# A decoder step on one core: sample attention in four column groups of TensorE, and the dilated groups' outputs combined beside it through DRAM

### What does this kernel compute?

```python
# sample tokens: q (8 sequences, 8 new tokens, 8 heads, 64), keys = cache + new, for each dilation group g
sc = einsum('nsgrd,nskgd->nsgrk', qg, kg) * (hd ** -0.5)
pexp, m, l = _masked_softmax_parts(sc, valid)        # then pexp @ v, unnormalised
# all tokens: the three groups are put together by their softmax denominators
wts = exp(m_all - m_all.max(0))
num = sum(wts[..., None] * outs);  den = sum(wts * ls);  out_a = num / den
y, h_last = s5_scan(u, ...);  zb = gelu(y)
out_b = zb * sigmoid(zb @ w_glu + b_glu)
mix = concatenate([out_a, out_b]) @ w_out_ab
```

### What does the change do?

Scores: the queries of a head pair and of both sequences lie in 32 columns (16 for each b), so four head pairs fill four column groups, each with its own 32 partitions of the result. The two sequences accumulate, zeros in the other's columns. Both key buffers are released at the end of the pair. Outputs: the turned probabilities of a column group (32 columns) are stationary, the values move (128 columns), the result has the 32 rows of a head pair; ACT copies it into `so`, PE turns it with two transposes, and DVE takes it. `kv_used` is still given after each b, `spv_mm` after the transposes.

The combination moves: `combine(2z)` and `combine(2z+1)` stand in DVE's stream between `pair_softmax` of pair z+1 and `pair_taken` of pair z. Their exponentials stand on ACT behind the copy into `so`. SP stores each tile `c_acc` to the new DRAM tensor `mix`, loads the next `og` tile, and after `y_mm` reads `mix` back whole. The transposes of the tiles stand on PE between the four units of the gated unit.

```diff
@@ PE, pair_scores
-                    rows = slice(64 * b, 64 * b + 64)
-                    def score(out, g, keys):
-                        for j in range(4):
-                            mm = pe.matmul(out, QB[:, g, j * 64:j * 64 + 64], keys[j], start=j == 0, stop=j == 3)
...
+                for n in range(6):
+                    g = n % 3
+                    bank, first, width = (0, P + 64 * g, 64) if n < 3 else (g, 0, SEEN[g])
+                    for b in range(2):
+                        for j in range(4):
+                            keys = KSN[:, 4 * g + j, :] if n < 3 else KK[g][b][:, j, :]
+                            mm = pe.matmul(psum[32 * j:32 * j + 32, bank, first:first + width], QB[:, g, b, 32 * j:32 * j + 32], keys,
+                                           start=b == 0, stop=b == 1)
+                        if n == 5:
+                            mm.then_inc(ss_mm, 1)
@@ PE, pair_outputs
-                    for j in range(4):
-                        out = psum[:, 6, b * 64 + j * 16:b * 64 + j * 16 + 16]
...
-                        for n in range(9):
-                            mm = pe.matmul(out, vb[:, n, j * P:(j + 1) * P], PT[:, 3 + n, cols], start=False, stop=n == 8)
+                    for n in range(12):
+                        rows = slice(0, 64 if n < 3 else P)
+                        for j in range(4):
+                            v = VSN[0:64, n, j * P:(j + 1) * P] if n < 3 else vb[:, n - 3, j * P:(j + 1) * P]
+                            mm = pe.matmul(psum[32 * j:32 * j + 32, 6, b * P:b * P + P], PT[rows, n, 32 * j:32 * j + 32], v,
+                                           start=n == 0, stop=n == 11)
                     mm.then_inc(kv_used, 1)
+                pe.wait_ge(so_made, som.add())
+                for b in range(2):
+                    mm = pe.transpose(psum[:, 6, 256 + b * P:256 + b * P + P], so[:, b * P:b * P + P], ident[:, :])
+                mm.then_inc(spv_mm, 1)
@@ ACT, sample attention
+            pair_exp()
+            for z in range(4):
+                pair_probs_turned()
+                if z < 3:
+                    pair_exp()
+                act.wait_ge(kv_used, kvu.add(2))
+                act.activation(so[:, :], psum[:, 6, 0:256], ACT.Copy).then_inc(so_made, 1)
+                for b in range(2):
+                    act.wait_ge(w_dif, n_sc.add())
+                    act.activation(c_w[...], c_w[...], ACT.Exp).then_inc(w_exp, 1)
@@ DVE, sample attention
+            for z in range(4):
+                if z < 3:
+                    pair_queries(z + 1)
+                    pair_softmax()
+                combine(2 * z)
+                combine(2 * z + 1)
                 pair_taken(z)
@@ SP, sample attention
+            def mixed(t):
+                sp.wait_ge(comb_made, t + 1)
+                sp.dma_start(mix[P * t:P * t + P, :], c_acc[...]).then_inc(mix_out[t % 2], 16)
+                if t < 6:
+                    load_outputs(t + 2)
+            load_outputs(0)
+            load_outputs(1)
             next_keys(1)
+            for z in range(4):
+                if z < 2:
+                    next_keys(z + 2)
+                if z < 3:
+                    next_values(z + 1)
+                mixed(2 * z)
+                mixed(2 * z + 1)
@@ PE, gated unit
+            def mixed_pair(k):
+                if k == 0:
+                    pe.wait_ge(mix_back, 16)
+                for b in range(2):
+                    t = 2 * k + b
+                    if k:
+                        pe.wait_ge(mix_low, t - 1)
+                    for c in range(4):
+                        mm = pe.transpose(psum[:, 6 + b, c * P:c * P + P], mix_in[...], ident[:, :])
+                    mm.then_inc(turned, 1)
+            features(W_GLU, ZH, ZL, kcs=4, n_units=4, after={k: lambda k=k: mixed_pair(k) for k in range(4)})
@@ ACT, gated unit
                 take(TMP[:, m % 2, :], m, m == 3, ACT.Sigmoid, ...)
                 if m:
                     high(HH[:, 3 + m, :], TMP[:, (m - 1) % 2, :], scaled, scl.add())
+                for b in range(2):
+                    act.wait_ge(turned, n_turn.add())
+                    act.activation(HH[...], psum[:, 6 + b, :]..., ACT.Copy).then_inc(mix_high, 1)
@@ DVE, gated unit
                 dve.tensor_tensor(TMP[...], TMP[...], ZB[:, m, :], ALU.mult).then_inc(scaled, 1)
                 low(HL[:, 4 + m, :], TMP[:, m % 2, :], HH[:, 4 + m, :])
+                for b in range(2):
+                    t = 2 * m + b
+                    dve.wait_ge(mix_high, t + 1)
+                    dve.tensor_tensor(HL[...], psum[:, 6 + b, :]..., HH[...], ALU.subtract).then_inc(mix_low, 1)
```

More of the change, by code:

```diff
@@ L219, in build @@
                              "y_taken", "turn_mm", "state_out"))
-        w_dif, w_exp, comb_made = sem("w_dif"), sem("w_exp"), sem("comb_made")
+        w_dif, w_exp, comb_made, so_made, mix_back, mix_high, mix_low = (
+            sem(n) for n in ("w_dif", "w_exp", "comb_made", "so_made", "mix_back", "mix_high", "mix_low"))
+        mix_out = (sem("mix_out0"), sem("mix_out1"))
         og_loaded = (sem("og_loaded0"), sem("og_loaded1"))
@@ L530, in _ @@
             store(a["st_p"], st_o[:, 0:2 * ST])
+            sp.wait_ge(y_mm, 4)
+            sp.dma_start(mix_in[:, :].rearrange("p (t c) -> p t c", t=8), mix.rearrange("(t p) c -> p t c", p=P)).then_inc(mix_back, 16)
             sp.wait_ge(out_done, stored.at)
[L534 to L544, removed]
             for layer in range(2):
@@ L944, in pair_scores @@
[L944 to L949, removed]
+                late(ss_masked, ssm_.add() - 1)
+                KK, off = [], 0
@@ L1058, in _ @@
             slot_ready()
-            features(W_GLU, ZH, ZL, kcs=4, n_units=4)
+            def mixed_pair(k):
[6 more added lines that the diff above has]
+                    for c in range(4):
+                        mm = pe.transpose(psum[:, 6 + b, c * P:c * P + P], mix_in[:, t * 512 + c * P:t * 512 + c * P + P], ident[:, :])
+                    mm.then_inc(turned, 1)
+            features(W_GLU, ZH, ZL, kcs=4, n_units=4, after={k: lambda k=k: mixed_pair(k) for k in range(4)})
             lo.add(4)
-            cmb = Count(comb_made)
             lo.add()
[L1065 to L1073, removed]
+            pe.wait_ge(mix_low, 8)
             for layer in range(2):
@@ L1409, in _ @@
             act.wait_ge(out_done, OUT_S5)
+            high(HH[:, 0:4, 0:SAMPLE], tiles(oas, 4), spv_taken, 4)
+            lo.add()
             for m in range(4):
@@ L1415, in _ @@
                     high(HH[:, 3 + m, :], TMP[:, (m - 1) % 2, :], scaled, scl.add())
+                for b in range(2):
+                    act.wait_ge(turned, n_turn.add())
+                    act.activation(HH[:, 0:4, SAMPLE + (2 * m + b) * P:SAMPLE + (2 * m + b + 1) * P],
+                                   psum[:, 6 + b, :].rearrange("p (k c) -> p k c", c=P), ACT.Copy).then_inc(mix_high, 1)
             high(HH[:, 7, :], TMP[:, 1, :], scaled, scl.add())
             lo.add(4)
[L1420 to L1429, removed]
             for layer in range(2):
@@ L1968, in pair_taken @@
             def pair_taken(z):
-                dve.wait_ge(kv_used, spv.add(2))
+                dve.wait_ge(spv_mm, spv.add())
                 for par in range(2):
                     rows = slice(64 * par, 64 * par + 64)
-                    src = psum[rows, 6, 0:128].rearrange("p (b j c) -> p b j c", b=2, j=4)[:, :, :, 8 * par:8 * par + 8]
-                    out = OAS[rows, :, bass.ds(z * 16, 16)].rearrange("p j (b q) -> p b j q", b=2)
-                    ins = copy(out, src)
-                    if par == 0:
-                        step(ins)
+                    for b in range(2):
+                        at = 16 * b + 8 * par
+                        src = psum[rows, 6, 256 + b * P:256 + b * P + P].rearrange("p (j c) -> p j c", j=4)[:, :, at:at + 8]
+                        ins = copy(OAS[rows, :, z * 16 + b * 8:z * 16 + b * 8 + 8], src)
+                        if not (par and b):
+                            step(ins)
                 ins.then_inc(spv_taken, 1)
@@ L2035, in _ @@
                 low(ZL[:, m, :], ZB[:, m, :], ZH[:, m, :])
+            dve.memset(HH[:, 0:4, PADS:T].bitcast(F32), 0.0)
+            dve.memset(HL[:, 0:4, PADS:T].bitcast(F32), 0.0)
+            low(HL[:, 0:4, 0:SAMPLE], tiles(oas, 4), HH[:, 0:4, 0:SAMPLE])
             for m in range(4):
@@ L2077, in _ @@
+                for b in range(2):
+                    t = 2 * m + b
+                    cols = slice(SAMPLE + t * P, SAMPLE + t * P + P)
+                    dve.wait_ge(mix_high, t + 1)
+                    dve.tensor_tensor(HL[:, 0:4, cols], psum[:, 6 + b, :].rearrange("p (k c) -> p k c", c=P), HH[:, 0:4, cols].bitcast(F32),
+                                      ALU.subtract).then_inc(mix_low, 1)
+            u.skip(4)
             for layer in range(2):
```

132 lines of the change are left out of this document (62 added, 70 removed).

### What does the profiler show before the change?

One profiled execution on the slowest core, in us unless ns is written; L12 is line 12 of the kernel. 1 busy time (PEld: TensorE's weight loads), 2 busy tenths in 40 slices (PEclk: granted clock), 3 DMA queues, 4 the chain that ended last, 5 costly groups with the idle time before them and its releaser, 6 DMA issues.

```text
span 3907.5 us, 51199 instructions
## 1 busy us (share of the span) xinstructions
PE 3503.4 (90%) x21017; PEld 3331.0 (85%) x21017; DVE 1485.0 (38%) x1844; ACT 910.9 (23%) x1876; POOL 993.4 (25%) x226
## 2 busy tenths in 40 slices
PE   5978999978987589999999889988689999999978
PEld 4977988966885579999999878977688999999968
DVE  7705021031124443333333566146225333333374
ACT  3106043150003142000000153067123000000151
POOL 2320221300000023333333323310031333333321
PEclk8989999977658799999999989999799999999989
DMA  2221211354350312222222402100102222222411
GB/s 104 88 80 41 92 58 44 117 157 157 115 150 10 131 35 81 89 89 89 93 103 91 167 35 81 46 28 0 76 35 81 75 74 74 74 74 74 149 46 58
DMA packets 81928, 318.71 MB, mean 82 GB/s; under 512 B 18888, under 2 KB 32008, under 8 KB 63880
## 3 DMA queue, kind: packets, MB, share of 16 engines
q1 hardware_dynamic: 81808, 316.99, 23.2%
HBM read 269.89 MB, written 103.14 MB: 95 GB/s over the span
## 4 chain that ended last, share of the span: by engine, by line
issue 34%; PE 25%; POOL 20%; DMA 13%; DVE 4%; ACT 3%; SPq 1%; POOLq 0%; ACTq 0%; DVEq 0%
DMA w_raw<-in_wall 12%; POOL w_lo L631 11%; PE psum L747 11%; POOL w_hi L629 9%; PE psum L974 3%; PE psum L772 3%; PE psum L940 2%; PE psum L819 2%; PE psum L844 1%; PE psum L972 1%; ACT pr L1268 1%; PE psum L688 1%; DVE h_hi L1651 1%; PE psum L1018 1%; PE psum L1023 1%
## 5 line engine op out<-in xcount | busy, mean ns | idle before, releaser
L629 POOL TENSOR_TENSOR w_hi<-w_raw,param 128x2184 fp32r<-128x2184 f32 x111 | 431.6, 3888 | 2858.7 <-PE psum L747 2290.4
L747 PE MATMUL psum<-h_hi,w_hi 128*128 128x364 f32 x2832 | 629.2, 331 | 37.1 <-ACT xa L1226 23.0
L747 PE MATMUL psum<-h_lo,w_hi 128*128 128x364 f32 x2544 | 565.5, 330 | 8.3 <-DVE h_hi L1651 8.3
L631 POOL TENSOR_TENSOR w_lo<-w_raw,w_hi 128x2184 fp32r<-128x2184 f32 x111 | 561.7, 5060 | 8.7
L747 PEld LDWEIGHTS psum<-h_hi,w_hi 128*128 128x128 f32 x2832 | 496.1, 190 | 38.7 <-ACT xa L1226 23.3
L747 PE MATMUL psum<-h_hi,w_lo 128*128 128x364 f32 x2304 | 510.8, 330 | 0.0
L2162 DVE TENSOR_TENSOR xa<-xa,psum 128x1092 f32<-128x1092 f32 x256 | 330.4, 1291 | 339.2 <-PE psum L747 339.0
L747 PEld LDWEIGHTS psum<-h_lo,w_hi 128*128 128x128 f32 x2544 | 443.4, 189 | 9.3 <-DVE h_hi L1651 9.1
L747 PEld LDWEIGHTS psum<-h_hi,w_lo 128*128 128x128 f32 x2304 | 401.9, 189 | 0.0
L1533 ACT ACTIVATE tmp<-tmp 128x1092 f32<-128x1092 f32 x64 | 71.5, 1118 | 1259.2 <-DVE tmp L2146 1259.2
L747 PE MATMUL psum<-hid_lo,w_hi 128*128 128x364 f32 x1536 | 339.4, 329 | 0.0
(11 more groups left out here) (309 smaller groups left out, 4836.4 us busy)
## 6 DMA issues: line engine op xcount, KB each, us to landing
w_raw<-in_wall SPq DMA_DIRECT2D x111, 1092.0 KB, 4.9
kt_sb<-in_kt SPq DMA_DIRECT2D x16, 1024.0 KB, 6.7
out_ovs<-in_v SPq DMA_DIRECT2D x8, 2032.0 KB, 15.2
x_keep<-xa SPq DMA_DIRECT2D x2, 4368.0 KB, 11.8
xd_late<-x_keep SPq DMA_DIRECT2D x2, 4368.0 KB, 13.8
out_oks<-in_kt SPq DMA_DIRECT2D x8, 1008.0 KB, 8.3
out_ovs<-in_v SPq DMA_DIRECT2D x8, 1008.0 KB, 9.0
og<-o_st SPq DMA_DIRECT2D x24, 264.0 KB, 2.0
```

The costliest lines, as they stand in the source:

```text
L629: pool.tensor_tensor(w_hi[b][:, :], w_raw[:, :], param[:, C_ONE:C_ONE + 1].broadcast_to([P, SLOT]), ALU.mult).then_inc(hi_made, 1)
L631: pool.tensor_tensor(w_lo[b][:, :], w_raw[:, :], w_hi[b][:, :].bitcast(F32), ALU.subtract).then_inc(split, 1)
L747: mm = pe.matmul(UNIT[s][:, c, :], w[:, kc, cols], x[:, kc, c * CH:(c + 1) * CH], start=first, stop=last)
```

### How fast was the old version?

| | |
|---|---|
| Median of three runs | 3908.93 us |
| The profiled execution | 3909.27 us, span 3907.5 us, 51199 instructions |
| PE busy | 3503.4 us, 90% of the span |
| DVE, ACT, POOL busy | 1485.0, 910.9, 993.4 us |
| Mean granted clock of PE | 0.925 |
| DMA | 318.71 MB, 82 GB/s over the span |

### What did the forecast say?

PE bounds the kernel, busy 90% of the span, with sample attention's matmuls at a bad rate, then waits for S5 loads and the combination. Savings of 109 + 41 = 150 us from 3909.3 give 3759 us, own range 3740 to 3780.

### Did it help?

New time over old: 0.959, so faster.

The changed kernel takes 3751.2 us (median of four runs, 3749.3 to 3752.6) against 3908.7 before: a ratio of 0.959, 95% interval 0.957 to 0.961, or 158 us less. The profiled execution took 3750.7 us. PE is busy for 187 us less (3503.4 before); DVE is busy for as long as before, ACT and POOL for 4 us less each.

The account below looks back on a forecast made before the run.

Parts of the forecast that it names:

- the overlap of two: Sample attention's matmuls on PE: passes in different column groups overlap two at a time, scores 13.3 us, outputs 11.0 a pair.
- rival 1: Scores and outputs: four groups at a time, a pair 27 us by engines, 33 by loads; 3744 us; 14%.
- rival 3: Outputs run at half clock, passes at 0.115 us, 11 us more for each of four pairs; 3803 us; 12%.
- The pair: One attention pair: gap 12.3, scores 13.3 and outputs 11.0 us, together 36.6 us against 65.9.
- The gap on DVE: Behind a pair's outputs: two combinations, then taking the pair and the next queries; scores(z+2) begin at +12.3 us.
- The loads: Attention's DMA: a pair moves 12.3 MB, at 390 GB/s 31 us, inside the 36.6 us of a pair but near.
- Rival 2: The loads bind: keys at 390, the rest at 250 GB/s, 45 us a pair; 3784 us; 12%.
- Paced by SP's issues: Value loads of the attention: a sequence's values land in about 9 us at 250 GB/s, held by SP's issuing.
- Scores(1): Second pair's scores: wait for pair 1's keys, which nothing hides; start at 892.5 us, end at 905.8.
- The attention: All four pairs: outputs(3) end at 1010 us, the last combined tile is made at 1020.5.
- S5 loads: Loads behind the last combined tile take 41.5 us (bounds 33 to 50); PE resumes at 1062.0, saving 109.
- Gated unit and combination: After the S5 loads: 57.4 us of combination go, added transposes and PE stalls cost some; saved 41 us (33 to 57).

Follow-up runs that it names:

- e6: The changed kernel without the value loads of pairs 1 to 3 and PE's waits for them (output differs): 3729.6 us.
- e2_two: The changed kernel with two column groups in turn, groups 0 and 1 first, then 2 and 3, otherwise the same products: 3761.2 us.
- e5: The changed kernel with a sequence's values loaded in 4 transfers instead of 13, the same bytes: 3765.1 us.
- e12: The changed kernel with the third group's value rows stored contiguously, still 13 transfers, eight of them into 64 partitions: 3750.6 us.
- e16: The changed kernel with the third group's value rows reordered and loaded in four transfers of 128 rows instead of eight of 64: 3731.7 us.

### Why the prediction came out

It said 3759 us and the kernel took 3751. The direction, the two savings and most of the places of the new waits were right. Two steps of the mechanism were wrong, in opposite directions: the overlap of two made the passes too slow, and pricing all loads of a pair at 390 GB/s made the loads too fast. That 3759 lies only 8 us from 3751 is in part luck, as these errors took most of each other away.

- **Scores and outputs.** "I take an overlap of two" failed, and with it 13.3 and 11.0 us: measured 6.5 to 7.0 and 5.8. The serial beat of 0.115 us, from which it was worked out, held. L1009 in the earlier trace rows used two column groups and could show only a factor of two; that both passes of a product share a group does not matter. So rival 1, with 14%, had the engine right: its outputs of 5.5 were 5.8. Its scores of 9.4 were still too slow, since the 64-column passes overlap too: 48 of them take 1.25 us from start to start (868.35 to 869.60), 0.026 each, where the forecast kept 0.0575. The half clock of rival 3 did not come where PE ran straight through, but it did behind PE's waits for loads. Windows of the changed kernel over the first pair's scores, its outputs, the second half of outputs(2) behind a wait for values, and the gated unit (stretch, length, busy of each engine, PEclk, DMA, GB/s) show 0.72, 1.00, 0.56 and 0.79. The 96 passes of the third take 5.2 us, where 96 at full clock take 2.9, half of 5.76:

```profile
868.35:875.00 6.65, 6.50 (x96) 3.22 (x96) 0.08 (x1) 0.00 (x0) 0.00 (x0) 0.72 1.07 223
...
898.80:904.60 5.80, 5.77 (x190) 4.92 (x188) 4.08 (x5) 1.51 (x2) 0.00 (x0) 1.00 0.91 334
...
969.80:975.00 5.20, 5.11 (x96) 4.13 (x96) 0.52 (x3) 0.01 (x1) 0.00 (x0) 0.56 1.05 369
...
1107.20:1149.50 42.30, 33.72 (x168) 32.79 (x168) 9.06 (x12) 8.88 (x11) 0.00 (x0) 0.79 0.00 0
```

- **The pair.** 36.6 us were forecast from PE and DVE; the ends of outputs (0) to (2) are 906.3, 937.3 and 975.0, so 31.0 and 37.7. The gap on DVE is real and was sized rightly: 12.4 us from the end of outputs(0) to scores(2), 12.3 forecast. But behind it the transfers set the time: without the values a pair is 25.5 us (e6), near the 27 that rival 1 has for the engines. The mean pair, 34.3 us, is near the 33 that rival 1 gave the loads. e2_two, which has the forecast's overlap, took 3761 us with pairs of 34.2, so the forecast's model of a pair was nearly sound for that overlap, 2.4 us too long.
- **The loads.** The forecast put 12.3 MB at 390 GB/s, 31 us a pair, though it had the values at 250. With each kind at its own rate, 7.6 MB at 400 and 4.7 MB at 260, they are 37 us (an estimate from the rates after), near the 37.7 of the second pair. Rival 2's 45 us is a slip: its own rates give 12 + 30 = 42. "Paced by SP's issues" does not hold in the changed kernel; e5, e12 and e16 put the rate on the 64 partitions. Nor does the row it was read from say so. The values are the first five slices of the second line of the earlier trace rows, at 219 to 258 GB/s, and the row above it in the same view has the DMA engines as busy there as in the slices at 350 to 510 behind them:

```profile
DMA  9999999999999850000000000000000000000000
```

Had the engines waited for issues, that row would have gaps. In other pairs of the kernel before they were not full (0.67 busy at 198 GB/s from 940 to 950 us), and there the issues may have set the pace.

- **Scores(1).** Forecast at 892.5, measured 892.4, both behind the keys of pair 1, but this match is luck. Scores(0) ended at 874.0 instead of 878.9, and the keys took 18 us from there instead of 13.6: the engines were still busy with pair 0's values and the two first `og` tiles, issued at 867.3.
- **The attention.** Last `comb_made` forecast at 1020.5, measured 1006.0, though the first scores began 2.7 us later. The 14.5 us are the faster passes, less what the loads took back.
- **S5 loads.** 41.5 us forecast (bounds 33 to 50), 46.3 measured: the stretch in which `d_mat` runs at mostly 100 to 170 GB/s was some 17 us long instead of 13. PE resumed at 1052.3, forecast 1062.0; saved 119, forecast 109.
- **Gated unit and combination.** Two PE waits of 4.4 us forecast, 4.2 each measured; eight transposes after them in 1.97 (2.2). The last tile was low at 1164.0, which is 160.4 before the 1324.35 of the earlier trace rows, so this part saved 41.4, forecast 41.
- **Sum.** 160 here, 158 at the end; forecast 150.

Two things are not settled. The unchanged work ahead of the attention ended 2.3 us later in the profiled execution; over all profiled executions here the first scores begin between 862.7 and 868.4 us, whatever the edit, so times read at one place of two traces differ by some us without a cause in the edit. And no run shows what made the S5 loads 4.8 us longer than forecast, or why `d_mat` is slow: the kernel loads it in eight transfers into 16 partitions each, the fewest of all, in pieces of 512 bytes, and neither was changed in a run.

### What carries over to other kernels?

Put small stationary tiles into as many column groups as there are and issue them in turn: here four groups made the passes 3.96 times as fast. A trace in which only two groups are used shows a factor of two and cannot tell what four will give. When an engine gets that much faster, add up the time of its loads, each kind of transfer at its own rate, before trusting a chain of engines, and look whether a slow kind writes only half of the partitions. Full DMA engines at half the rate are the sign in the trace. Two edits that each save alone do not add when one of them moves work into the time that the other has taken out.

### What did the runs show of the hardware?

- fp32 products of 32 stationary columns in four column groups: 22.8, 11.5 and 5.8 us for 192 passes with one, two and four groups in turn, a factor of 3.96. The Trainium skill ("TensorE: Matmul & The Clock Gate", Part 3, Measured speedup vs the span model) has 2.38 for three groups; the gain here, 3.96 for four, is nearer to the number of groups.
- Loads into 64 partitions ran at 180 to 230 GB/s (e5), into 128 at about 390 (e16), with packets of the same size. The stride of these rows in DRAM made no difference (3750.6 against 3751.2 us, e12).
- Fewer, larger transfers were slower here (3765 us with 4, 3751 with 13). That the two half-width ones then stand in one block is the likely reason; no run shows it.
